# Head projections two at a time as seven products of half blocks

**Trace summary.** The page is one execution under the profiler, slowest core; times in us unless marked ns, Lnnn a source line. Parts: engine busy times, 40 slices in busy tenths (PEclk is TensorE's granted clock), DMA queues, the critical chain, the costliest instruction groups (busy, mean ns, idle before and its releaser), DMA issues. The chain is left out here.

```text
span 2054.9 us, 37829 instructions
## 1 busy us (share of the span) xinstructions
PE 1962.2 (95%) x16140; PEld 1397.4 (68%) x16140; DVE 956.2 (47%) x2294; ACT 584.1 (28%) x1476; POOL 250.5 (12%) x240
## 2 busy tenths in 40 slices
PE   7899999999999999999999999699888999999998
PEld 5567666666767676656777777555667888888643
DVE  4456464646464655233666666444324123333222
ACT  3223242323232323203444444333350000111000
POOL 1001010101010010120000000022224532111000
PEclk9899999999999999999999999999898999999999
DMA  5101010101111102043000000398692114111021
GB/s 148 41 12 53 23 43 22 44 22 44 32 34 33 33 13 84 19 137 94 12 22 11 2 11 1 128 305 318 244 386 76 41 31 133 41 42 42 30 82 56
DMA packets 122106, 151.37 MB, mean 74 GB/s; under 512 B 28387, under 2 KB 105547, under 8 KB 113404
## 3 DMA queue, kind: packets, MB, share of 16 engines
q1 hardware_dynamic: 110436, 76.68, 12.6%
q0 software_dynamic: 11504, 72.27, 9.7%
HBM read 136.83 MB, written 16.26 MB: 75 GB/s over the span
## 5 line engine op out<-in xcount | busy, mean ns | idle before, releaser
L870 PE MATMUL g_ps<-hT,W 128*128 128x352 f32 x1440 | 493.7, 471 | 0.2
L870 PEld LDWEIGHTS g_ps<-hT,W 128*128 128x128 f32 x1440 | 250.9, 191 | 100.7 <-ACT g_zh L723 4.0
L1767 PE MATMUL p_ps<-hT,Wpair 128*128 128x352 f32 x384 | 128.8, 464 | 1.8 <-PEq L1438 1.8
L691 POOL TENSOR_TENSOR g_ss<-g_ss,g_half 128x18 f32<-128x18 f32 x8 | 25.8, 3224 | 623.0 <-DVE g_ss L1185 623.0
L2892 DVE TENSOR_TENSOR m_TA<-m_ps,m_TA 128x528 f32<-128x528 f32 x56 | 38.9, 706 | 129.0 <-PE m_ps L2738 129.0
L1158 DVE SCALAR_TENSOR_TENSOR KV<-X,taps,KV 128x1024 f32<-128x1024 f32 x72 | 92.0, 1278 | 0.9
L1914 ACT ACTIVATE p_Ps<-p_Ps,p_nmx 128x128 f32<-128x128 f32 (+7 forms) x64 | 49.7, 777 | 146.1 <-DVE p_nmx L1945 146.1
L2386 ACT COPY s_XT<-s_ps 128x512 f32<-128x512 f32 x128 | 66.1, 599 | 71.3 <-PE s_ps L2171 71.3
L1767 PEld LDWEIGHTS p_ps<-hT,Wpair 128*128 128x128 f32 x384 | 67.7, 194 | 25.8 <-issue 3.0
L1800 PE MATMUL p_ps<-slcT,W 64*128 64x256 f32 (+1 forms) x320 | 79.2, 376 | 0.8 <-ACT W L1900 0.8
L2171 PE MATMUL s_ps<-identity,s_G 128*128 128x128 f32 x512 | 65.1, 279 | 12.8 <-ACT s_XT L2386 8.9
(11 more groups left out here) (479 smaller groups left out, 3939.7 us busy)
## 6 DMA issues: line engine op xcount, KB each, us to landing
W<-in_w_in_dram SPq DMA_DIRECT2D x32, 512.0 KB, 3.8
n_x<-in_x_prompt_dram SPq DMA_DIRECT2D x8, 512.0 KB, 7.3
g_S<-in_state_gdn_dram SPq DMA_DIRECT2D x8, 512.0 KB, 5.1
out_dram<-g_S POOLq DMA_DIRECT2D x8, 512.0 KB, 3.8
Wpair<-in_w_in_dram SPq DMA_DIRECT2D x16, 256.0 KB, 3.3
WS<-in_w_in_dram SPq DMA_DIRECT2D x8, 512.0 KB, 4.4
m_WS<-in_w_in_dram SPq DMA_DIRECT2D x8, 512.0 KB, 4.7
WS<-in_x_prompt_dram SPq DMA_DIRECT2D x8, 512.0 KB, 3.2
```

Source lines behind the costliest of these rows:

```text
L870: ins = pe.matmul(ps[:, k.bank, 0:w], W[:, c_, kt, :], hT[:, kt, t0:t0 + w], start=kt == 0, stop=kt == KT - 1)
L1767: ins = pe.matmul(ps[:, fill_bank(n), 0:w], W[:, "qz".index(x), kt, :], hT[:, kt, t0:t0 + w], start=kt == 0, stop=kt == KT - 1)
```

**Old kernel.**

- time, median of 3 runs: 2055.82 us (2055.32 to 2060.55)
- profiled execution: 2056.67 us, span 2054.9 us
- TensorE matmul busy: 1962.2 us (95%), 16140 recorded passes
- VectorE busy: 956.2 us (47%)
- ScalarE busy: 584.1 us (28%)
- GpSimd busy: 250.5 us (12%)
- projections of the heads (L870): 1440 passes, 493.7 us busy, 0.2 us idle before them

**Task.**

```
h = rmsnorm(x)
P = h @ w_in                          # q, k, v, z of the heads are columns of P
qkv = silu(causal_conv(P_qkv))        # width 4, raw last rows are an output
q, k = l2norm(q), l2norm(k)
o, S = gated_delta_chunked(q, k, v, g, beta, S0)
o_A = rmsnorm(o) * gain * silu(z)     # per head
...
y = x + w_out(sigmoid(gA) * (o_A @ w_branch_a) + sigmoid(gB) * (o_B @ w_branch_b))
```

**Change tried.** The 28 projections of heads 1 to 7 for k, q, v and of heads 0 to 6 for z are taken in 14 pairs: (k, q) of the next head, and (z of this head, v of the next). `hT` is split into two halves of channels by two halves of tokens (B11 to B22), the two weights into two halves of channels each (A11 to A22), and the pair is made from seven block products instead of eight, after Strassen and Winograd. Each product has two quarters of 264 tokens with four matmuls each. GpSimd makes the sums of weights (four of 128x512 per pair, into `SW` and in place) and, once, four sums of blocks of `hT`, which are kept in the room of `oAT`. ScalarE copies the first product out of PSUM; VectorE adds the six others into place (`drain`), at places between its other work (`drain_at`). The raw sample rows get their own tile `XS`, with one more small copy. A head's gated output stays in `zh` and is stored to DRAM (`spill`), and the seven stored outputs are loaded into `oAT` in the attention stage; the last head's z is projected as before. The tables give how many matmuls stand at each place, in one stream over all heads, 24 matmuls of the first pair ahead of the first head.

```diff
+PRODUCTS = ("p1", "p2", "p6", "p7", "p5", "p4", "p3")
+HEAD_FILLS = [("F0", 4), ("L0", 2), ("L1a", 1), ("L1b", 2), ("L2a", 1), ("L2b", 3), ("L3a", 1), ("L3b", 3), ("L4a", 1),
+              ("L4b", 2), ("Y32", 2), ("U32", 3), ("Y64", 4), ("U64", 4)]
+HEAD_FILLS += [(f"{x}{t}", n) for t in range(PT) for x, n in (("Va", 2), ("Vb", 3), ("Vc", 2))]
+HEAD_FILLS += [("V8", 2), ("S8", 5), ("G", 4), ("end", 12)]
+LAST_FILLS = [("F0", 3), ("L0", 2)] + [(f"L{m}{x}", 1) for m in range(1, 5) for x in "ab"]
...
+def double(s):
+    i = s // 2
+    return ((i + 1, "k"), (i + 1, "q")) if s % 2 == 0 else ((i, "z"), (i + 1, "v"))
+FIRST_FILL = 48
...
+        TC = oAT[:].rearrange("p h t -> p (h t)").rearrange("p (s k n) -> p s k n", s=4, k=4)
+        T1, T2, T3c, T4 = (TC[:, n] for n in range(4))
...
# GpSimd
+                        gp.tensor_tensor(S1, A21, A22, ALU.add).then_inc(s_ready, 1)
...
+                        gp.tensor_tensor(S4, A12, S2, ALU.subtract).then_inc(s_ready, 1)
...
# TensorE
-                    ins = pe.matmul(ps[:, k.bank, 0:w], W[:, c_, kt, :], hT[:, kt, t0:t0 + w],
+                if kt == 0 and n >= 2:
+                    bank_free(pe, n - 2)
...
+                    left, right = {
+                        "p1": (W[:, at[x1], 0:4], B11), "p2": (W[:, at[x1], 4:8], B21), "p6": (SW[:, 1], T2),
+                        "p7": (W[:, at[x2], 0:4], T3c), "p5": (SW[:, 0], T1), "p4": (W[:, at[x2], 4:8], T4),
+                        "p3": (SW[:, 2], B22)}[x]
+                    ins = pe.matmul(bank[:, 0:T // 4], left[:, kt, :], right[:, kt, q * (T // 4):(q + 1) * (T // 4)],
+                                    start=kt == 0, stop=kt == 3)
...
-                fill(4)
+                fill("S8")
                 if more:
                     decays(i + 1, 0)
                     decays(i + 1, 1)
-                    fill(3)
+                    fill("G")
                     decays(i + 1, 2)
-                fill(len(next_parts + kv_parts))
+                fill("end")
...
# VectorE
+            def drain(upto):
+                while todo and stream.ends[todo[0]] <= upto:
...
+                    v.wait_ge(proj_filled, k.full)
+                    if x == "p2":
...
+                        ins = v.tensor_tensor(d11, bank, d21, ALU.add)
+                    elif x == "p6":
+                        ins = v.tensor_tensor(d12, bank, d21, ALU.add)
...
+                    elif x == "p5":
...
+                        v.tensor_tensor(d22, bank, d21, ALU.add)
+                        ins = v.tensor_tensor(d12, bank, d12, ALU.add)
...
                 v.wait_ge(o_rooted, i + 1)
                 v.tensor_tensor(Ot[:], Ot[:], rep(so[:], 2, P), ALU.mult).then_inc(o_ready, 1)
                 if more:
+                    drain_at("G")
                     lower(i + 1)
+                    drain_at("end")
                     silu(i + 1, "v")
...
# ScalarE, in head_turn
                 if more:
+                    keep_at("S8")
+                    z_gate(i)
                     decays(i + 1)
-                    evac(i, "z", 0)
                     tanh(i + 1, "v")
...
# stage_prompt, SyncE
+            sp.dma_start(g.oAT[:, 0:HEADS - 1, :], g.spill.rearrange("h p t -> p h t")).then_inc(a_loaded, 16)
```

More of the change, by code:

```diff
@@ L546, in stage_gdn @@
         W, X3, preT = g.W, g.X3, g.preT
-        XW = 3 + SEQ + NB * 7
+        TC = oAT[:].rearrange("p h t -> p (h t)").rearrange("p (s k n) -> p s k n", s=4, k=4)
+        T1, T2, T3c, T4 = (TC[:, n] for n in range(4))
+        B11, B12, B21, B22 = (hT[:, 4 * k:4 * k + 4, r * (T // 2):(r + 1) * (T // 2)] for k in range(2) for r in range(2))
+        z_last = oAT[:, HEADS - 1, :]
         kv_room = g.KV[:].rearrange("p t n -> p (t n)")
@@ L555, in stage_gdn @@
         A = sb("A", [P, TT, P])
-        Dm = A
+        kdm = A[0:SAMPLE, 0:NB, :]
+        SW = sb("SW", [P, 3, 4, P])
+        XS = sb("XS", [P, 3, NB * 7])
         turned_sums = WT[:, 0:2 * TT * Q].rearrange("p (x t j) -> p x t j", x=2, t=TT)
@@ L564, in stage_gdn @@
         Yp = sb("Yp", [P, TT, Q])
-        T64, Y64 = sb("T64", [64, PT, 64]), sb("Y64", [64, PT, 64])
         Ot = sb("Ot", [P, TT, P])
         zt = sb("zt", [P, T])
+        T64, Y64 = (zt[0:64, n * 512:(n + 1) * 512].rearrange("p (t n) -> p t n", n=64) for n in range(2))
         S = sb("S", [P, P])
@@ L612, in quad, with double_done, double_taken, bank_free @@
             return bank[:, 0:len(us) * P].rearrange("p (t d) -> p t d", d=P)
+        def double_done(eng, s):
+            eng.wait_ge(proj_filled, RP.at("p31", s).full)
+        def double_taken(eng, s):
+            eng.wait_ge(drained, stream.taken(stream.at("p31", s)))
+        def bank_free(eng, n):
+            eng.wait_ge(drained if stream.by_dve[n] else kept, stream.taken(n))
+        def place(s, row, half, q):
+            x = double(s)[row][1]
+            t0 = half * (T // 2) + q * (T // 4)
+            return zh[:, t0:t0 + T // 4] if x == "z" else X3[:, at[x], 3 + t0:3 + t0 + T // 4]
+        def z_room(i):
+            return zh[:] if i + 1 < HEADS else z_last
         def rows_of(t):
@@ L659, in _ @@
             load_weights("q", 1)
+            sp.wait_ge(proj_filled, RP.at("v2", 0).full)
+            load_weights("v", 1)
             for i in range(HEADS):
                 if i:
[L662 to L668, removed]
@@ new lines, in _ @@
+                    sp.dma_start(g.spill[i - 1], zh[:]).then_inc(spilled, 16)
+                if i + 1 < HEADS:
+                    double_done(sp, 2 * i)
+                    if i + 2 < HEADS:
+                        load_weights("k", i + 2)
+                        load_weights("q", i + 2)
+                    else:
+                        sp.dma_start(W[:, at["q"], :, :], w_rows[:, :, C_Z + (HEADS - 1) * P:C_Z + HEADS * P]
+                                     ).then_inc(z_loaded, 16)
+                    if i + 2 == HEADS:
+                        double_done(sp, 2 * i + 1)
+                        sp.dma_start(kvW[0], w_rows[:, :, C_KV:C_KV + 384]).then_inc(kvw_loaded[0], 16)
+                    else:
+                        double_done(sp, 2 * i + 1)
+                        load_weights("v", i + 2)
+                        load_weights("z", i + 1)
@@ L678, in _ @@
+                if i + 2 == HEADS:
                     sp.wait_ge(y_half, 3 * HEADS + 3)
-                    sp.dma_start(kvW[1], cols[:, :, C_KV + 384:C_KV + 768]).then_inc(kvw_loaded[1], 16)
-                    for n in range(2):
-                        sp.wait_ge(kvw_loaded[n], 16)
+                    sp.dma_start(kvW[1], w_rows[:, :, C_KV + 384:C_KV + 768]).then_inc(kvw_loaded[1], 16)
+            for n in range(2):
+                sp.wait_ge(kvw_loaded[n], 16)
+            sp.wait_ge(spilled, 16 * (HEADS - 1))
@@ L691, in root, with sums @@
                 gp.tensor_tensor(ss[:], ss[:], half[:], ALU.pow).then_inc(rooted, 1)
+            def sums(s, first, last):
+                (h1, x1), (h2, x2) = double(s)
+                A11, A12, A21, A22 = (W[:, at[x], 4 * k:4 * k + 4, :] for x in (x1, x2) for k in range(2))
+                S1, S2, S4 = (SW[:, n] for n in range(3))
+                for n in range(first, last):
+                    if n == 0:
+                        if s:
+                            double_done(gp, s - 1)
+                        gp.wait_ge(w_loaded[x1], 16 * h1 + 16)
+                        gp.wait_ge(w_loaded[x2], 16 * h2 + 16)
+                        gp.tensor_tensor(S1, A21, A22, ALU.add).then_inc(s_ready, 1)
+                    elif n == 1:
+                        gp.wait_ge(s_ready, 4 * s + 1)
+                        gp.tensor_tensor(S2, S1, A11, ALU.subtract).then_inc(s_ready, 1)
+                    elif n == 2:
+                        gp.tensor_tensor(A21, A11, A21, ALU.subtract).then_inc(s_ready, 1)
+                    else:
+                        gp.wait_ge(s_ready, 4 * s + 2)
+                        gp.tensor_tensor(S4, A12, S2, ALU.subtract).then_inc(s_ready, 1)
+            gp.tensor_tensor(T1, B12, B11, ALU.subtract).then_inc(t_ready, 1)
+            gp.wait_ge(t_ready, 1)
+            gp.tensor_tensor(T2, B22, T1, ALU.subtract).then_inc(t_ready, 1)
+            sums(0, 0, 2)
+            gp.tensor_tensor(T3c, B22, B12, ALU.subtract).then_inc(t_ready, 1)
             root(0)
+            sums(0, 2, 3)
+            gp.wait_ge(t_ready, 2)
+            gp.tensor_tensor(T4, B21, T2, ALU.subtract).then_inc(t_ready, 1)
+            sums(0, 3, 4)
             for i in range(HEADS):
                 if i + 1 < HEADS:
+                    sums(2 * i + 1, 0, 4)
                     root(i + 1)
@@ L698, in _ @@
                 gp.dma_start(gdn_p[0, 0, ds(i, 1)].rearrange("a k v -> (a k) v"), S[:]).then_inc(S_stored, 16)
+                if i + 2 < HEADS:
+                    sums(2 * i + 2, 0, 3)
                 gp.wait_ge(dve_emptied, RD.at("S8b", i).done)
@@ L703, in _ @@
```

(219 more changed lines are left out.)

83 lines of the change are left out of this document (41 added, 42 removed).

**Predicted.** TensorE was taken to bound the stage of the eight heads: 55 us from fewer columns, minus 40 us of stalls, plus 4 us of filled idle time, 19 us gained. Predicted 2037 us, 8 times in 10 between 2015 and 2058 us.

**Outcome.** The kernel now needs 1.2% more time.

The changed kernel takes 2084.53 us (median of 4 runs, 2077.53 to 2086.15) against 2057.02 us for the kernel before beside it: a ratio of 1.0125, 95% interval 1.0097 to 1.0153. It is slower by 27.5 us, where 19 us less was forecast; the time lies outside the range that was given.

The account below looks back on a forecast made before the run.

Parts of the forecast that it names:

- The GpSimd sums should stay hidden: In the stage of the heads, the GpSimd sums, the spill and its reload should stay hidden; no loss counted.
- TensorE's columns bound the stage, and fewer of them are worth about 55 us: Stage of the eight heads: TensorE bounds it; fewer projection columns over seven heads give back 55 us.
- The bound given with it: Projections: per head 96 matmuls (59.8 us) become 112 shorter ones (49.8 us), so seven heads give some 60 us at most.
- In the tail TensorE will wait about 5 us in each of six heads: Head tails: drains stand behind last taps, normalisation and mask multiplication; TensorE stands some 5 us in six tails, 30 us.
- Half products made ahead fill idle time at the stage's start: Start of the heads' stage: half products made ahead fill idle time, counted as 4 us gained.
- Elsewhere 1 to 2 us of waiting in each of seven heads: Outside the tails, TensorE stands about 1 to 2 us in each of seven heads, counted as 10 us.
- The way named to the other side: Most likely way to slower: each of 24 drains holds up TensorE 0.4 us, 67 us over seven heads, giving 2068 us.

**Why the prediction was wrong.**

The forecast was 55 us gained by fewer columns on TensorE, 40 us lost to waiting for VectorE's additions, and 4 us from idle time filled at the start: 19 us faster. Measured were 27.5 us slower. The main cause of the slowdown: VectorE could not drain the products in time, so TensorE stood still. It was kept from it in two ways, and each was shown by a run. First, GpSimd's elementwise sums held VectorE's copies and taps for as long as they ran: without the four sums of `hT` the kernel took 2065.46 us, without the sums of weights 2066.49 us, against 2084.53 us with both. Second, the additions in a head's tail stood behind VectorE's longest run of other work: with the same additions placed between the taps it took 2053.59 us. With all three edits it took 2021.11 us, 36 us under the kernel before (2057.1 us); no single one does more than draw level with it. The second way had been forecast, the first had not.

- **The GpSimd sums should stay hidden: this is the step that failed.** They were off TensorE's path, and their results were in time: the trace lists no wait of TensorE for GpSimd in the stage. Their price was paid by VectorE. At the start a copy of 24 columns lasted 3.63 us, because a sum over 2112 columns of 4.66 us ran beside it; TensorE then waited 14.3 us for ScalarE, and ScalarE for VectorE's taps. In each tail a weight sum of 1.26 us held a small tap for 1.3 us, which lengthened TensorE's wait from 2.74 to 4.17 us; a tail took 23.2 us in the mean of six with the sums of weights and 20.8 us without. Left out one at a time the two kinds gave 19 + 18 = 37 us, and left out together, with the tail reordered, 32 us; none of it was in the sum.
- **TensorE's columns bound the stage, and fewer of them are worth about 55 us: right in kind, too high in size.** With both kinds of sums left out and the tail reordered 36 us came (2021.11 us); with 20 of the 28 additions per head left out too it was 40 us (2017.03 us), no clear difference. The price of a new pass (one of the two records of a matmul) was read from long groups, 0.2225 us for 264 columns. Counted in the traces from the start of each projection matmul to the start of TensorE's next matmul, one head's projections took 60.2 us before (192 passes, 0.314 us each) and 54.9 us with all three edits (224 passes, 0.245 us each): 5.3 us a head, 37 us in seven. Between the matmuls of the levels, where the groups are short, 58 passes took 15.7 us (0.27 us each) and 48 had taken 16.4 us; so the levels did not shrink (31.3 us in the mean of six heads, 31.2 us before), while the scan got 2.5 us and the tail 2.1 us shorter. The bound given with it has a slip: 59.8 - 49.8 = 10 us a head makes 70 us in seven heads, not 60.
- **In the tail TensorE will wait about 5 us in each of six heads, since the first addition stands behind the normalisation: right.** The traces show a wait of 4.2 to 4.4 us in six tails, and more behind it because the next 16 passes ran at first at 1.2 GHz (in the tail shown 5.27 instead of 3.55 us). Moving the additions gave 31 us back, 6 x 5 = 30 us having been counted.
- **Half products made ahead fill idle time at the stage's start: undone by the sums.** The matmuls right behind head 0's scan started at 199.54 us instead of 178.65 us; without the sums of `hT` they started at 180.11 us, with the same half products made ahead. The work moved ahead is missing at the other end: the last head's tail, where 32 projection passes stand instead of 80, took 18.7 us in place of 33.3 us.
- **Elsewhere 1 to 2 us of waiting in each of seven heads: too much.** The scan took 36.72 us as changed and 35.98 us with all three edits, so 0.7 us; the levels took no longer as changed (31.2 us in the mean of six heads) than with the edits (31.3 us).
- **The way named to the other side, that each of 24 drains holds TensorE up by 0.4 us: not what happened.** It came nearer to the measured time (2068 us forecast), but by luck, from a wrong cause: leaving out 20 of the 28 additions per head moved the time by 4 us, once the holding and the order were mended.

The sum as the runs have it: 36 us gained, 63 us lost to GpSimd's holding and to the order in the tail, so 27 us slower. In the traces the stage of the heads ends 36 us earlier with all three edits than before (842.38 instead of 878.78 us): 26.5 us come from six heads (96.4 to 92.0 us each) and 14.6 us from the last head's tail, and 4.7 us are lost at the start and in the stretch ahead of that tail. Not settled: why a pass in a short group costs more, and why the stages behind the heads took 5.6 us longer in that execution.

**What to carry to other kernels.**

Work given to an idle engine is free only if it takes nothing from the busy ones: look in the trace for instructions of a neighbour whose length changed, not for waits, since a held instruction shows as busy (VectorE's busy time rose by 128 us for 196 x 0.42 = 82 us of additions, and fell by 17 and 38 us when the one or the other kind of sum was left out). When a drain moves to an engine that works in program order, place each drain where its bank fills, between the long operations; with two banks, one late drain stops the producer. And price a matmul by groups of the length that the schedule will have: here 0.27 us a pass in short groups, 0.2225 us in long ones.

**What the runs showed of the hardware.**

In these traces a GpSimd sum with two inputs in SBUF held some VectorE operations until it ended, however small they were: a copy of 128x3 took 4.62 us beside a sum of 4.67 us, and 0.17 us without it. The Trainium skill, page "SBUF — State Buffer", section "SBUF: two separate sides", says that the port pair that the two engines share is "an exclusive lock, not a bandwidth split", and that an operation that finds it taken waits for the whole instruction of the other; the rows above agree.

Not all operations are held. Beside three weight sums (503.47 to 507.34 us in the changed kernel) the eight state updates, with one tensor input from PSUM, took 2.91 us, and a reduction with one input 1.35 us; before, with no sum beside them, 2.90 and 1.35 us. The Trainium skill, page "GPSIMD Engine Reference", section "Specifications", names as contending the VectorE instructions with two SBUF inputs or in a mode that uses two ports; the taps, with two SBUF inputs, were held, in line with that. The copies and the 128x1024 scaling (0.75 us alone, 1.82 us beside a sum) have one tensor input and were held too; in which mode they ran, no row here shows.

GpSimd's sums were lengthened in turn: weight sums that take 1.27 us elsewhere took 2.20 and 2.26 us at the start, beside VectorE's taps of v.

The granted clock of TensorE was 0.50 (1.2 GHz) in the 2.2 us after a wait of 4.17 us, and so after the 14.3 us at the start (0.50 from 95 to 99 us). After a wait of 2.74 us, in the six tails of the kernel without the sums of weights, it stayed at 1.00 (2.4 GHz) twice and was 0.50 to 0.67 in the first 2 us four times: the length of the wait alone did not decide it. The difference was worth 5.27 - 3.67 = 1.6 us on 16 passes.
